# Trunk layer on eight cores: two sum buffers placed elsewhere, the gate chain and the split weights earlier in the engines' orders, convolutions begun on ScalarE

## The chip, the cores and the metric

The kernel runs on 8 NeuronCores of one Trainium2 chip, one program for all of them, each with its own data; no core waits for another. The metric is device time in microseconds (us) of the slowest core. Engines are named as in the profile: PE is TensorE's matmuls, PEld its weight loads, DVE is VectorE, ACT is ScalarE, POOL is GpSimd, SP is SyncE, which issues most transfers.

## The reference

One transformer-like layer in fp32: 512 latent tokens with 256 context tokens before them, width 2048. Cut to what the change touches:

```
mod  = silu(c) @ w_ada + b_ada              # six rows of 2048: shift, scale, gate, twice
z    = modulate(x, mod, 0) @ w_in           # columns: q 512, kv 256, rotary key 64, u 1024, v, o, gates
c_kv = rms_norm(z[kv], g_kv);  c_q = rms_norm(z[q], g_q)
u    = silu(dwconv3(z[u], conv_w) + conv_b) # three taps over the tokens
gates= z[gates] + b_gate                    # log_sigmoid, running sums and running maxima over the tokens
y    = [attention(c_q, c_kv, rotary key), mlstm(u, v, gates) * sigmoid(o)] @ w_out
x    = layer_norm(alpha*x + mod*y);  x = layer_norm(alpha*x + mod*conv_ffn(modulate(x, mod, 3)))
```

## The kernel before

The time falls into four parts. In the **opening** (0 to about 165 us) SP streams the shift and scale columns of `w_ada` (32 blocks `wada`), PE multiplies them, and the modulated input is written as a high and a low part, `hT_hi` and `hT_lo` (16 tiles of 128 rows). The **projection part** (to about 458 us) computes z. After it come **attention and mLSTM** (to about 630 us) and the output projection with the **FFN**, fed by a stream of 148 blocks of 1 MB.

The projection part is a list `UNITS` of 56 units; the weights of each are one block `raw` of 512 KB, `io["z_w"][n]`. A **split** unit (`early` 0 to 9 but 6 and 7; `u`) computes 128 columns for all 768 tokens in three passes of two matmuls: ACT copies the block to `w_hi` (`hi_part`, L714), DVE subtracts to get `w_lo` (`lo_part`, L1022), and PE does 48 matmuls (L1492, L1494 for `early`; L1534, L1535 for `u`). Column block c of u takes two such units, (u,c,0) and (u,c,1), over half of the rows each. A **narrow** unit (q, o, nope, rope, uk; L1553, L1571, L1588, L1603) reads its block as it is. This text calls unit n simply n: 8 and 9 are the last early units (`EARLY0`, `EARLY1`), 10 to 15 are q, 16 is (u,1,0) (`U1`), and from there a u unit is followed by one or two narrow ones: u are 16, 18, 21, 23, 26, 29, 31, 34, 37, 39, 42, 45, 47 and 50; 51 to 55 are rope and uk.

Three buffers hold `raw` blocks (`RAWS`), so SP may fetch block n when unit n-3 has let go of its own: a narrow one when PE is done with it, a split one when DVE has made its `w_lo`. SP issues in the order of the list. Before block 23 it waits for the gate chain (`gates_ready`) to send a row to memory (L523).

Everything on ACT and DVE is written out by unit: a loop over n, in which each engine does what is tabled for n and then goes on. So an instruction that waits holds up all that stands behind it. In the loop of DVE stand:

- `SPLIT_AHEAD` (L128): at which unit the two parts of a coming block are made, for most blocks b at b-2;
- `DVE_ADA` (L139 to L153): the other four rows of `w_ada` in 96 blocks `dve_w` of 512 KB, which POOL fetches into five buffers and DVE multiplies and adds (L1115 for the first of 16, L1118 for the others). POOL fetches block m when block m-5 has been used. Blocks 3 and 4, and so all behind them, wait for the kv norm (`normed`, L626): their buffers lie over `sq_kv`, the squares of the kv columns;
- `norm` (L1124), the rms norm of kv, and `gate_step` (L1068), eight steps of the gates' running sums and maxima, made in turn at units 17, 18 and 19; they need `soft` from ACT (L797 to L799), which needs the biased gates (L1196);
- `convolve(c)` (L1133): for two parts, middle tap and bias (L1146), left tap (L1149), right tap (L1152), six instructions; it follows (u,c,1).

PE sums each 16 finished `dve_w` products with four matmuls (L1610, `SUM_AT`).

In the opening SP fetches blocks 0 to 6 beside the `wada` blocks (`FETCH_BESIDE`, L133), then block 7, then waits until PE has used all 32 `wada` blocks, sends for `kr_rot`, and only then fetches block 8.

## Time and profile before

| what | value |
|---|---|
| median of 3 runs | 1133.28 us (1132.48 to 1134.01) |
| the profiled execution's own time | 1140.84 us |
| its span, slowest core (core 2) | 1139.3 us; the cores from 1118.6 to 1139.3 |
| PE busy | 901.6 us, 79% |
| DVE busy | 630.5 us, 55% |
| ACT busy | 365.9 us, 32% |
| POOL busy | 230.8 us, 20% |
| moved by DMA | 315.7 MB, mean 277 GB/s |

A busy share is an average over the four parts, which have different limits. PE waits inside the projection part are found with the view of waits for a window of time; where a resource is short is found with the view of windows, one stretch at a time.

### The profile page before, as it was taken

What the parts mean: (1) busy time and instruction counts of PE and PEld (TensorE: products, weight loads), DVE (VectorE), ACT (ScalarE), POOL (GpSimd) and SP (SyncE); (2) the same over time, 40 slices, a digit from 0 to 9 for tenths busy, and PEclk for the clock granted to TensorE, in tenths of its full rate; (3) what the DMA queues carried; (4) which work ended last, traced back from release to release, by engine and by line L of the source; (5) the groups of instructions that cost most, each with busy time, mean ns of one, the idle gap of its engine ahead of it and who ended that gap; (6) DMA issues with size and microseconds to landing.
All of it is one profiled execution on the core that took longest, in us unless ns stands there. A gap on an engine that the chain in (4) does not pass through costs nothing.

```text
span 1139.3 us, 12571 instructions; the slowest of 8 cores (1118.6 to 1139.3 us)
## 1 busy us (share of the span) xinstructions
PE 901.6 (79%) x4292; PEld 560.7 (49%) x4292; DVE 630.5 (55%) x616; ACT 365.9 (32%) x383; POOL 230.8 (20%) x217
## 2 busy tenths in 40 slices
PE   3488889818978785979999869698899898876765
PEld 0155555515755675456687534455555555522211
...
GB/s 262 339 323 322 327 151 114 171 179 289 322 276 310 339 293 285 316 237 218 99 199 311 267 310 231 112 298 341 336 328 345 333 337 338 342 332 337 343 333 142
DMA packets 60414, 315.72 MB, mean 277 GB/s; under 512 B 7217, under 2 KB 7865, under 8 KB 36015
## 3 DMA queue, kind: packets, MB, share of 16 engines
...
q8 instruction: 36, 0.59, 0.2%
q14 instruction: 27, 0.22, 0.1%
...
## 4 chain that ended last, share of the span: by engine, by line
PE 43%; DMA 30%; DVE 15%; issue 6%; ACT 4%; POOL 1%; DVEq 0%; SPq 0%; POOLq 0%; ACTq 0%
PE ps L1880 14%; DMA ring<-stream 12%; DMA wada<-ada 8%; DVE ring_lo L1344 6%; DMA dve_w<-ada 4%; DMA raw<-z_w 4%; PE ps L1494 3%; DVE dve_acc L1118 3%; ACT s_hi L919 3%; PE ps L1535 2%; PE ps L1864 2%; PE ps L1509 2%; PE ps L1984 2%; PE ps L1492 2%; PE ps L1534 1%
## 5 line engine op out<-in xcount | busy, mean ns | idle before, releaser
L1344 DVE TENSOR_TENSOR ring_lo<-ring,s_hi 128x2048 fp32r<-128x2048 f32 (+1 forms) x107 | 259.2, 2450 | 66.5 <-ACT s_hi L919 66.5
L919 ACT ACTIVATE s_hi<-ring 128x2048 fp32r<-128x2048 f32 (+1 forms) x107 | 197.5, 1862 | 93.6 <-PE ps L1880 74.2
L1880 PE MATMUL ps<-s_hi,x_st 128*128 128x512 f32 (+1 forms) x352 | 143.2, 412 | 33.2 <-DVE ring_lo L1344 32.8
L1880 PE MATMUL ps<-ring_lo,x_st 128*64 128x512 f32 (+1 forms) x352 | 138.1, 403 | 0.0
L1118 DVE SCALAR_TENSOR_TENSOR dve_acc<-dve_w,cT_s,dve_acc 128x1024 f32<-128x1024 f32 x90 | 115.4, 1282 | 40.8 <-DMA dve_w<-ada 36.2
L629 POOL DMA_DIRECT2D dve_w<-ada x96 | 50.8, 530 | 394.4 <-DVE dve_acc L1118 180.5
L1984 PE MATMUL ps<-ring,h_all 128*64 128x512 f32 x352 | 85.3, 611 | 38.8 <-DMA ring<-stream 37.7
L1022 DVE TENSOR_TENSOR w_lo<-raw,w_hi 128x1024 fp32r<-128x1024 f32 x22 | 26.9, 1221 | 157.1 <-ACT w_hi L714 149.8
L1880 PEld LDWEIGHTS ps<-s_hi,x_st 128*128 128x128 f32 (+1 forms) x352 | 58.6, 167 | 80.9 <-issue 54.2
L1509 PE MATMUL ps<-wada,cpad 128*32 128x512 f32 x256 | 45.2, 785 | 45.5 <-DMA wada<-ada 45.5
L1534 PE MATMUL ps<-hT_hi,w_hi 128*128 128x256 f32 x112 | 35.2, 314 | 51.0 <-DVE w_lo L1022 50.9
L1390 DVE TENSOR_TENSOR down_sb<-ps,gate 128x512 f32<-128x512 f32 x2 | 1.4, 692 | 133.1 <-PE ps L1984 133.1
L1984 PEld LDWEIGHTS ps<-ring,h_all 128*64 128x64 f32 x352 | 25.6, 138 | 96.3 <-issue 96.1
L1880 PE MATMUL ps<-s_hi,x_lo 128*66 128x512 f32 x176 | 71.1, 404 | 0.0
L1880 PEld LDWEIGHTS ps<-ring_lo,x_st 128*64 128x64 f32 (+1 forms) x352 | 48.8, 139 | 24.8 <-issue 1.6
L714 ACT ACTIVATE w_hi<-raw 128x1024 fp32r<-128x1024 f32 x22 | 23.2, 1055 | 106.2 <-DMA raw<-z_w 104.7
L1534 PEld LDWEIGHTS ps<-hT_hi,w_hi 128*128 128x128 f32 x112 | 22.5, 201 | 58.5 <-issue 58.4
L647 POOL TENSOR_TENSOR conv<-gT,vecs 128x256 f32<-128x256 f32 x11 | 24.6, 2238 | 126.5 <-ACT gT L966 126.5
L1535 PE MATMUL ps<-hT_hi,w_hi 128*128 128x512 f32 x112 | 46.3, 414 | 0.0
L1535 PE MATMUL ps<-hT_hi,w_lo 128*128 128x512 f32 x112 | 46.1, 412 | 0.0
L1535 PE MATMUL ps<-hT_lo,w_hi 128*128 128x512 f32 x112 | 45.9, 410 | 0.0
L1553 PE MATMUL ps<-raw,h_own 128*66 128x512 f32 x96 | 44.2, 595 | 1.2 <-DMA raw<-z_w 1.1
...
## 6 DMA issues: line engine op xcount, KB each, us to landing
ring<-stream SPq DMA_DIRECT2D x148, 1024.0 KB, 18.7
...
```

The source lines that it names most:

```text
L629: pool.dma_start(dve_w[m % ADA_SLOTS][:], io["ada25"][i, k]).then_inc(dve_w_in[m % ADA_SLOTS], 16)
L919: nc.scalar.activation(s_hi[:, n % HI, cols], ring[SLOT_OF[n]][:, cols], ACT.Copy).then_inc(s_hi_ready, 1)
L1022: nc.vector.tensor_tensor(w_lo[:, s % 2, :], raw[:, n % RAWS, :], w_hi[:, s % 2, :].bitcast(F32), ALU.subtract).then_inc(lo_ready, 1)
L1118: nc.vector.scalar_tensor_tensor(acc[:], w[:], cT[:, k:k + 1], acc[:], ALU.mult, ALU.add)\
L1344: nc.vector.tensor_tensor(ring_lo[SLOT_OF[n]][:, cols], ring[SLOT_OF[n]][:, cols], s_hi[:, n % HI, cols].bitcast(F32), ALU.subtract).then_ ...
L1494: mm = nc.tensor.matmul(ps[:, 2 * p + i, :], lhs, hh[:, kt, CTX:TOK], start=first, stop=last)
L1509: mm = nc.tensor.matmul(ps[32 * k:32 * k + 32, 6, :], cpad[:, 4 * s + k, :], wada[:, s, k, :], start=(s == 0), stop=(s == 3))
L1534: nc.tensor.matmul(ps[:, 2 + x, 0:CTX], lhs, hh[:, kt, 0:CTX], start=first, stop=last)
L1535: mm = nc.tensor.matmul(ps[:, x, :], lhs, hh[:, kt, CTX:TOK], start=first, stop=last)
L1553: mm = nc.tensor.matmul(ps[0:NT, bank, :], h_own[:, flat(kt, NT)], raw[:, n % RAWS, e * 512:(e + 1) * 512], start=(kt == 0), stop=(kt == K ...
L1880: mm = nc.tensor.matmul(dst[0:rows, :], lhs, w[:, cols], start=first and p == 0, stop=last and p == len(stationary) - 1)
L1984: mm = nc.tensor.matmul(ps[r * OWN:(r + 1) * OWN, c, :], h_all[:, f, :], ring[SLOT_OF[n]][:, cols], start=(f == 0), stop=(f == FC - 1))
```

## The change

It does seven things.

1. The squares of kv go to two buffers, `sq_kv[0]` at 131 and `sq_kv[1]` at 199; `rms_kv` and `kr_tmp` go to 172, under an accumulator that is first used later. `z_sq` goes to a PSUM bank. Blocks 3 and 4 of `dve_w` then wait only for the last `hT_lo` tile (`h_lo_ready`).
2. `DVE_ADA` begins at unit 9 with five blocks and spreads the rest so that fewer are left for later units.
3. `SPLIT_AHEAD` is b-3 for most blocks.
4. The gates' bias is added at unit 12, ACT makes `soft` at 13, the eight gate steps stand at units 14, 15 and 16.
5. `begin_conv(c)` on ACT makes the middle tap and bias; DVE's `convolve` keeps four instructions.
6. At a unit in `SPLIT_AHEAD` two `dve_w` blocks at most stand ahead of the split, the others behind it.
7. SP fetches blocks 7 and 8 in the last round of the opening, without waiting for the 32 `wada` blocks; `kr_rot` comes after block 9.

```diff
-SPLIT_AHEAD = {max(a, b - RAWS + 1): b for a, b in zip([EARLY1] + U_SPLITS, U_SPLITS)}
+SPLIT_AHEAD = {max(a, b - RAWS): b for a, b in zip([EARLY1] + U_SPLITS, U_SPLITS)}
...
-FETCH_BESIDE = {1: [0, 1], 2: [2], 3: [3], 4: [4], 5: [5], 6: [6]}
+FETCH_BESIDE = {1: [0, 1], 2: [2], 3: [3], 4: [4], 5: [5], 6: [6], 7: [7, 8]}
...
-_share = {("u", 0): 4.2, ("u", 1): 3.0, ("q", 0): 1.0, ("q", 1): 1.0}
-_weight = [_share.get((u[0], u[2]), 1.7) if n > EARLY1 + 3 else 0.0 for n, u in enumerate(UNITS)]
+_first = {EARLY1: 5, EARLY1 + 1: 2, EARLY1 + 2: 2, EARLY1 + 3: 2, EARLY1 + 4: 2, EARLY1 + 5: 1, EARLY1 + 6: 1, U1: 2}
+_share = {("u", 0): 4.1, ("u", 1): 2.7}
...
-    kr_tmp = at("kr_tmp", [ROPE, LAT], 131)
+    kr_tmp = at("kr_tmp", [ROPE, LAT], 172)
...
-    sq_kv = at("sq_kv", [P, KVK, TOK], 164)
-    rms_kv = at("rms_kv", [P, TOK], 170)
+    sq_kv = [at("sq_kv0", [P, TOK], 131), at("sq_kv1", [P, TOK], 199)]
+    rms_kv = at("rms_kv", [P, TOK], 172)
...
                 elif m == 3:
-                    pool.wait_ge(normed, 2)
+                    pool.wait_ge(h_lo_ready, KT)
...
+            def begin_conv(c):
+                n = UNITS.index(("u", c, 1)) if c else EARLY1
+                act.wait_ge(split_done, split_index(n) + 1)
+                if c == 1:
+                    act.wait_ge(normed, 2)
+                elif c == 2:
+                    act.wait_ge(arow_sent, 16)
+                    act.wait_ge(cols_turned, 1)
+                for src, dst, m in conv_parts(c):
+                    last = nc.scalar.activation(dst, src, ACT.Identity, scale=vec(V_MLW + UK + c), bias=vec(V_MLB + c))
+                last.then_inc(conv_begun, 1)
...
+                if kind == "u" and half == 1:
+                    begin_conv(c)
-                if n == U1 + 1:
+                if n == EARLY1 + 4:
 
                     act.wait_ge(biased, 1)
...
             def convolve(c):
-                n = UNITS.index(("u", c, 1)) if c else EARLY1
-                dve.wait_ge(split_done, split_index(n) + 1)
...
+                dve.wait_ge(conv_begun, c + 1)
+                parts = conv_parts(c)
                 w = [vec(V_MLW + UK * i + c) for i in range(3)]
-                for src, dst, m in parts:
-                    last = nc.vector.tensor_scalar(dst, src, w[1], vec(V_MLB + c), ALU.mult, ALU.add)
-                own_chain.after(last)
...
             for n in range(EARLY1, NU):
-                if n in SPLIT_AHEAD:
-                    lo_part(SPLIT_AHEAD[n])
...
+                tiles = DVE_ADA.get(n, [])
+                if n == EARLY1:
+                    add_tiles(tiles)
+                    tiles = []
+                elif n in SPLIT_AHEAD:
+                    add_tiles(tiles[:2])
+                    tiles = tiles[2:]
+                if n in SPLIT_AHEAD:
+                    lo_part(SPLIT_AHEAD[n])
+                add_tiles(tiles)
...
-                if n > U1:
-                    while step < min(8, 3 * (n - U1)):
+                if n > EARLY1 + 4:
+                    while step < min(8, 3 * (n - EARLY1 - 4)):
                         gate_step(step)
```

What moves, as the two built programs list it. Line numbers are each program's own: after the change L1045 is the `w_lo` subtraction, L1138 and L1141 are the `dve_w` products, L1161 and L1164 the convolution's left and right taps, L1106 to L1124 the gate steps.

DVE, from the last `hT_lo` tile of the opening on, before:

```order
L1033 TENSOR_TENSOR hT_lo<-xmod,hT_hi 128x768
L1146 TENSOR_SCALAR uT<-ps,vecs 128x256
L1146 TENSOR_SCALAR uT<-ps,vecs 128x512
L1149 SCALAR_TENSOR_TENSOR uT<-ps,vecs,uT 128x255
L1149 SCALAR_TENSOR_TENSOR uT<-ps,vecs,uT 128x511
L1152 SCALAR_TENSOR_TENSOR uT<-ps,vecs,uT 128x255
L1152 SCALAR_TENSOR_TENSOR uT<-ps,vecs,uT 128x511
L1188 TENSOR_TENSOR kr_tmp<-ps,kr_rot_s 64x512
L1189 TENSOR_TENSOR krg<-krg,kr_rot_s 64x512
L1190 TENSOR_TENSOR krg<-krg,kr_tmp 64x512
L1115 TENSOR_SCALAR dve_acc_97<-dve_w_88,cT_s 128x1024
L1022 TENSOR_TENSOR w_lo<-raw,w_hi 128x1024
```

and with the change:

```order
L1056 TENSOR_TENSOR hT_lo<-xmod,hT_hi 128x768
L1138 TENSOR_SCALAR dve_acc_97<-dve_w_88,cT_s 128x1024
L1141 SCALAR_TENSOR_TENSOR dve_acc_97<-dve_w_89,cT_s,dve_acc_97 128x1024
L1141 SCALAR_TENSOR_TENSOR dve_acc_97<-dve_w_90,cT_s,dve_acc_97 128x1024
L1141 SCALAR_TENSOR_TENSOR dve_acc_97<-dve_w_91,cT_s,dve_acc_97 128x1024
L1141 SCALAR_TENSOR_TENSOR dve_acc_97<-dve_w_92,cT_s,dve_acc_97 128x1024
L1161 SCALAR_TENSOR_TENSOR uT<-ps,vecs,uT 128x255
L1161 SCALAR_TENSOR_TENSOR uT<-ps,vecs,uT 128x511
L1164 SCALAR_TENSOR_TENSOR uT<-ps,vecs,uT 128x255
L1164 SCALAR_TENSOR_TENSOR uT<-ps,vecs,uT 128x511
L1141 SCALAR_TENSOR_TENSOR dve_acc_97<-dve_w_88,cT_s,dve_acc_97 128x1024
L1141 SCALAR_TENSOR_TENSOR dve_acc_97<-dve_w_89,cT_s,dve_acc_97 128x1024
```

Five products now stand right behind the opening, four more behind the first convolution, which has lost two instructions.

DVE, up to the `w_lo` of unit 21 (its last row before; the ninth row after, whose first row is the `w_lo` of unit 18), before:

```order
L1146 TENSOR_SCALAR uT<-ps,vecs 128x512
L1149 SCALAR_TENSOR_TENSOR uT<-ps,vecs,uT 128x255
L1149 SCALAR_TENSOR_TENSOR uT<-ps,vecs,uT 128x511
L1152 SCALAR_TENSOR_TENSOR uT<-ps,vecs,uT 128x255
L1152 SCALAR_TENSOR_TENSOR uT<-ps,vecs,uT 128x511
L1083 TENSOR_TENSOR gi<-gi,soft 4x2x512
L1084 TENSOR_TENSOR gi<-gi,soft 4x255
L1085 TENSOR_TENSOR gi<-gi,soft 4x255
L1087 TENSOR_REDUCE ginit<-gi 4x2
L1089 TENSOR_TENSOR ginit<-ginit,soft 4x1 x2
L1095 SCALAR_TENSOR_TENSOR gf<-gi,ginit 4x512
L1022 TENSOR_TENSOR w_lo<-raw,w_hi 128x1024
```

and with the change:

```order
L1045 TENSOR_TENSOR w_lo<-raw,w_hi 128x1024
L1118 SCALAR_TENSOR_TENSOR gf<-gi,ginit 4x512
L1122 TENSOR_TENSOR soft<-gf,soft 4x2x512
L1123 TENSOR_SCALAR soft<-soft 4x2x512
L1124 TENSOR_SCALAR gf<-gf 4x2x512
L1141 SCALAR_TENSOR_TENSOR dve_acc_98<-dve_w_90,cT_s,dve_acc_98 128x1024
L1141 SCALAR_TENSOR_TENSOR dve_acc_98<-dve_w_91,cT_s,dve_acc_98 128x1024
L1141 SCALAR_TENSOR_TENSOR dve_acc_98<-dve_w_92,cT_s,dve_acc_98 128x1024
L1045 TENSOR_TENSOR w_lo<-raw,w_hi 128x1024
L1141 SCALAR_TENSOR_TENSOR dve_acc_98<-dve_w_88,cT_s,dve_acc_98 128x1024
L1161 SCALAR_TENSOR_TENSOR uT<-ps,vecs,uT 128x255
L1161 SCALAR_TENSOR_TENSOR uT<-ps,vecs,uT 128x511
```

The convolution of (u,1) stood ahead of this `w_lo` and now stands behind it; the gate chain is finished ahead of it.

SP, at the end of the opening, before (`wada` blocks of the last round first):

```order
L485 DMA wada<-ada 128x2048 [waits ada_used] x4
L479 DMA raw<-z_w 128x1024 [waits lo_ready]
L500 DMA mod_row_99<-bias 4x512
L500 DMA mod_row_100<-bias 4x512
L513 DMA kr_rot_s<-kr_rot 64x1088 [waits ada_used]
L479 DMA raw<-z_w 128x1024 [waits lo_ready]
L479 DMA raw<-z_w 128x1024 [waits whole_done] x2
```

and with the change:

```order
L491 DMA wada<-ada 128x2048 [waits ada_used] x4
L485 DMA raw<-z_w 128x1024 [waits lo_ready] x2
L485 DMA raw<-z_w 128x1024 [waits whole_done]
L506 DMA mod_row_99<-bias 4x512
L506 DMA mod_row_100<-bias 4x512
L519 DMA kr_rot_s<-kr_rot 64x1088 [waits ada_used]
L485 DMA raw<-z_w 128x1024 [waits whole_done]
```

Block 8 is asked for right behind the last `wada` blocks and no longer behind `kr_rot`.

## Rows read from the trace of the kernel before

**Rows 1.** Waits of every engine, 165 to 262 us: total, times, longest.

```profile
POOL dve_w L629 <- DVE zkv L1130: 61.9, 1, 61.9
PE ps L1534 <- DVE w_lo L1022: 30.0, 1, 30.0
```

**Rows 2.** Timeline of PE: start, duration, line, idle before. Unit starts; the last row: attention.

```profile
200.60 0.36 PE L1534 MATMUL ps<-hT_hi,w_hi 128*128 128x256 f32 x1
...
252.99 0.55 PE L1534 MATMUL ps<-hT_hi,w_hi 128*128 128x256 f32 x1 [29.96 <-DVE w_lo L1022]
...
285.16 0.55 PE L1534 MATMUL ps<-hT_hi,w_hi 128*128 128x256 f32 x1 [4.25 <-DVE w_lo L1022]
...
422.57 0.39 PE L1534 MATMUL ps<-hT_hi,w_hi 128*128 128x256 f32 x1
...
457.92 0.38 PE L1696 MATMUL ps<-ident,zkv 128*128 128x128 f32 x2
```

**Rows 3.** Windows: busy PE, PEld, DVE, ACT, POOL (instructions), granted clock, DMA share, GB/s.

```profile
223.00:253.00 30.00, 0.04 (x2) 0.04 (x1) 23.94 (x28) 0.00 (x0) 4.31 (x9) 0.54 0.65 213
285.00:422.00 137.00, 117.54 (x587) 87.30 (x588) 96.29 (x96) 20.82 (x25) 30.07 (x57) 0.93 0.92 306
800.00:900.00 100.00, 91.42 (x420) 57.21 (x419) 81.53 (x36) 72.28 (x56) 48.81 (x29) 1.00 1.00 335
```

**Rows 4.** Timelines of SP, ACT, PE and DVE around the end of the opening.

```profile
152.65 18.30 SPq L479 DMA_DIRECT2D raw<-z_w  x5
...
160.04 1.06 ACT L714 ACTIVATE w_hi<-raw 128x1024 fp32r<-128x1024 f32 x1 [7.37 <-DMA raw<-z_w]
...
166.45 0.36 PE L1492 MATMUL ps<-hT_hi,w_hi 128*128 128x256 f32 x1 [3.72 <-DVE hT_lo L1033]
...
170.74 0.96 DVE L1033 TENSOR_TENSOR hT_lo<-xmod,hT_hi 128x768 fp32r<-128x768 f32 x1 [0.19 <-ACT hT_hi L706]
```

**Rows 5.** Groups of instructions by form, whole span: busy us, mean ns.

```profile
L1118 DVE SCALAR_TENSOR_TENSOR dve_acc<-dve_w,cT_s,dve_acc 128x1024 f32<-128x1024 f32 x90 | 115.4, 1282 | 40.8 <-DMA dve_w<-ada 36.2 <-DVE soft L1080 0.2 <-DVE dve_acc L1118 0.2
...
L1022 DVE TENSOR_TENSOR w_lo<-raw,w_hi 128x1024 fp32r<-128x1024 f32 x22 | 26.9, 1221 | 157.1 <-ACT w_hi L714 149.8 <-PE ps L1535 7.1 <-DVE gf L1095 0.2
...
L1610 PE MATMUL ps<-dve_acc,pick_s 128*4 128x512 f32 x32 | 14.9, 592 | 3.2 <-DVE dve_acc L1118 3.2
...
L1146 DVE TENSOR_SCALAR uT<-ps,vecs 128x512 f32<-128x512 f32 x8 | 6.4, 802 | 0.0
```

**Rows 6.** Windows, columns as in rows 3, around single steps of DVE, ACT and PE.

```profile
185.90:191.70 5.80, 5.80 (x14) 1.62 (x13) 5.39 (x10) 1.48 (x1) 0.00 (x0) 1.00 0.56 158
201.50:203.80 2.30, 2.30 (x15) 2.02 (x14) 2.30 (x6) 1.32 (x2) 0.00 (x0) 1.00 0.69 210
207.90:215.10 7.20, 7.20 (x37) 5.35 (x37) 6.90 (x3) 6.20 (x5) 0.00 (x0) 1.00 0.39 129
208.30:214.40 6.10, 6.10 (x31) 4.38 (x30) 6.00 (x3) 5.79 (x5) 0.00 (x0) 1.00 0.35 107
233.50:239.30 5.80, 0.00 (x0) 0.00 (x0) 5.44 (x6) 0.00 (x0) 0.53 (x1) 0.50 0.75 303
247.00:251.50 4.50, 0.00 (x0) 0.00 (x0) 4.07 (x8) 0.00 (x0) 0.00 (x0) 0.50 0.21 83
252.90:263.00 10.10, 10.01 (x50) 8.62 (x51) 7.30 (x7) 2.31 (x6) 1.58 (x3) 0.85 0.54 168
301.10:309.90 8.80, 8.80 (x52) 7.60 (x52) 1.72 (x2) 1.06 (x1) 1.05 (x2) 1.00 0.98 339
```

**Rows 7.** Waits of PE, 262 to 422 us.

```profile
PE ps L1534 <- DVE w_lo L1022: 20.9, 5, 6.7
PE ps L1610 <- DVE dve_acc L1118: 3.2, 2, 2.6
```

**Rows 8.** Waits of PE, 422 to 460 us.

```profile
PE ps L1588 <- DVE qr L1211: 9.8, 2, 8.4
```

**Rows 9.** Transfers of raw blocks, 200 to 450 us.

```profile
DMA to landing us min/median/max: 3.7/6.9/11.3
```

More of the change, by code:

```diff
@@ L144 @@
 DVE_ADA = {}
-_share = {("u", 0): 4.2, ("u", 1): 3.0, ("q", 0): 1.0, ("q", 1): 1.0}
-_weight = [_share.get((u[0], u[2]), 1.7) if n > EARLY1 + 3 else 0.0 for n, u in enumerate(UNITS)]
+_first = {EARLY1: 5, EARLY1 + 1: 2, EARLY1 + 2: 2, EARLY1 + 3: 2, EARLY1 + 4: 2, EARLY1 + 5: 1, EARLY1 + 6: 1, U1: 2}
+_share = {("u", 0): 4.1, ("u", 1): 2.7}
+_fixed = IN_STREAM * KT - sum(_first.values())
+_weight = [_share.get((u[0], u[2]), 1.3) if n > U1 else 0.0 for n, u in enumerate(UNITS)]
+_weight = [_first.get(n, w * _fixed / sum(_weight)) for n, w in enumerate(_weight)]
 _m = 0
@@ L449, in raw_freed, with conv_parts @@
                 eng.wait_ge(whole_done, whole_index(m) + 1)
-    def chunk_index(n):
-        return split_index(n) // 2
+    def conv_parts(c):
+        x = (c - 1) % 2
+        in_ctx, in_lat = (ps[:, 2 + x, 0:CTX], ps[:, x, :]) if c else (ps[:, 5, CTX:2 * CTX], ps[:, 3, :])
+        return [(in_ctx, uT[:, c, 0:CTX], CTX), (in_lat, uT[:, c, CTX:TOK], LAT)]
     def pieces(n):
@@ L752, in _ @@
                     keep_wide(zkv[:, 0, :], n, 1)
+                    act.wait_ge(z_kept, 2)
+                    nc.scalar.activation(sq_kv[0][:], zkv[:, 0, :], ACT.Square)
                 elif n == EARLY1:
@@ L756, in _ @@
                     act.wait_ge(z_kept, 1 + KVK)
[L757 to L758 removed]
+                    nc.scalar.activation(sq_kv[1][:], zkv[:, 1, :], ACT.Square).then_inc(z_kept, 1)
+                    begin_conv(0)
                 elif n == U1:
@@ L777, in _ @@
                     act.wait_ge(whole_done, whole_index(n) + 1)
-                    own_chain.after(nc.scalar.activation(z_sq[:], ps[0:NT, 6, :], ACT.Square, accum_out=stat[0:NT, 40:41]))
+                    own_chain.after(nc.scalar.activation(ps[0:NT, 7, :], ps[0:NT, 6, :], ACT.Square, accum_out=stat[0:NT, 40:41]))
                     nc.scalar.activation(stat[0:NT, 41:42], stat[0:NT, 40:41], ACT.Sqrt, bias=eps[0:NT, :],
@@ L1168, in keep_mod_row5, with add_tiles @@
                 nc.vector.tensor_tensor(mod_row5[:], ps[0:4, 2, :], mod_row[1][:], ALU.add).then_inc(row_ready, 1)
+            def add_tiles(tiles):
+                for i, k in tiles:
+                    m = i * KT + k
+                    add_ada(m, dve_w[m % ADA_SLOTS], dve_w_in[m % ADA_SLOTS], m // ADA_SLOTS + 1)
             step = 0
             for n in range(EARLY1, NU):
-                if n in SPLIT_AHEAD:
-                    lo_part(SPLIT_AHEAD[n])
                 kind, c, half = UNITS[n]
@@ L1178, in _ @@
                     norm(1, zkv, KVK, V_GKV, rms_kv, TOK)
-                for i, k in DVE_ADA.get(n, []):
-                    m = i * KT + k
-                    add_ada(m, dve_w[m % ADA_SLOTS], dve_w_in[m % ADA_SLOTS], m // ADA_SLOTS + 1)
+                tiles = DVE_ADA.get(n, [])
[8 more added lines that the diff above has]
+                add_tiles(tiles)
                 if n == EARLY1:
@@ L1190, in _ @@
                     nc.vector.tensor_tensor(kl, kl, kr_tmp[:], ALU.add).then_inc(kr_ready, 1)
-                elif (kind, c, half) == ("q", 3, 0):
+                elif n == EARLY1 + 3:
                     dve.wait_ge(gate_in, 64)
```

23 lines of the change are left out of this document (6 added, 17 removed).

## The prediction

> **What bounds the kernel now.** I went from the page to the view of waits, then window by window. The change touches the projection part, from unit 16 at 200.6 us to the first matmul of attention at 457.9 [rows 2]. The views show three things there.
>
> First, one long wait. PE stands still for 29.96 us until unit 21's `w_lo` is there [rows 1, 2]; in that window DVE is busy for 23.9 of 30 us and DMA moves 213 GB/s [rows 3]. So DVE is not slow, it is late: POOL waited 61.9 us for the kv norm before it fetched `dve_w` block 3 [rows 1], and those blocks and the gate chain stand ahead of this `w_lo` in DVE's order.
>
> Second, shorter waits of the same kind: 20.9 us in five for `w_lo` and 3.2 us in two for the sums, up to 422 us [rows 7], then 9.8 us in two for DVE's rope steps [rows 8]. The 20.9 includes the 4.25 us ahead of unit 26 [rows 2].
>
> Third, a floor under them. From 285 to 422 us PE is busy for 117.5 of 137 us while DMA is at share 0.92 and 306 GB/s; with share 1.00 it moves 335 [rows 3]. Once the waits shrink, DMA is next.
>
> **The change, part by part.** Times are those of the profiled execution. The clock column tells its part: the window over the long wait has 0.54, one right after it, around unit 21, has 0.85 and lasts 10.0 us of PE; a unit with no wait before it has 1.00 and takes 8.8 [rows 3, 6]. So removing a long wait also gives back 1.2 us in the next unit.
>
> *Block 8 fetched sooner.* SP asks for it at 152.65, behind `kr_rot`; ACT waits for it 7.37 us, to 160.04, and PE waits 3.72 us for `hT_lo` [rows 4]. With it in place ACT and DVE go on as soon as the last `wada` products are turned, some 7 us sooner, more than PE's wait, so PE gains the whole **3.7 us**. `kr_rot` comes later on SP, behind block 9, but is needed only after unit 11, over 20 us on: nothing. The last `hT_lo` tile, now at 170.7 [rows 4], comes near 164.5, and POOL may then fetch blocks 3 and 4 instead of at about 215.
>
> *DVE up to unit 16.* Convolution 0 is ready for DVE at about 184.1: its input 3.7 us sooner, and on ACT first the second square and the two operations priced below, an estimate of 1.9 us together (before, DVE began at 185.98, some 0.1 behind ACT's copy of the input [rows 6]). Then DVE does the rest of the convolution and the key's rotation, 5.4 us before and 1.3 less now; eight products where there was one, at 1.28 us; the gate bias, 2.3; one `w_lo`, 1.2 [rows 5, 6]. That is 4.1 + 10.4 + 2.3 + 1.2 = 18.0 and some 0.3 between them: `w_lo` of 16 at 202.4. PE would be ready near 197 (200.6 less 3.7). So unit 16 starts at 202.5 and not 200.6: the first 3.7 us are spent, and **1.9 us** more are lost.
>
> *Middle taps on ACT.* On DVE the longer of the two takes 0.80 us [rows 5]; the pair is about 1.3. I price ACT's pair the same, as its engine is idle in these windows except for short operations (2.3 of 10.1 us around unit 21 [rows 6]). It puts up to 1.1 us ahead of DVE's part, which is still shorter, so neither gain nor loss: bounds 0 to 1 us for each of eight. The Trainium skill (ScalarE: Activation LUTs, "Rules for kernel authors") speaks against it: multiply and add belong on VectorE. By the same page's "What ACT_TABLE_LOAD costs" an ACTIVATE with two pointer operands takes some 0.37 us plus 0.83 ns an element, an estimate of 1.4 us for the pair; the sum would be 0.1 us worse a column block.
>
> *The gate chain before unit 18.* Behind that `w_lo` DVE now has: one product 1.3, a wait for `soft` of about 0.8 (ACT starts it after the bias, near 198.5, and takes 5.9 as before), gate steps 0 to 2 5.8, one product 1.3, steps 3 to 5 4.5, the norm 7.2, two products 2.1 (the first of 16 is short), one `w_lo` 1.2 [rows 5, 6]: 24.2 us, so unit 18's `w_lo` is ready at 226.6. PE is through 16 and 17 at 202.5 + 8.8 + 1.9, plus a wait of 1 us for the kv root, near 214.3. It waits **12.3 us**, a new wait. Unit 18 then takes 10.0, units 19 and 20 with a turn 4.0: unit 21 starts at 240.8 instead of 252.99. DVE does gate steps 6 and 7 (4.0), three products and the next `w_lo` by 236, ahead of PE. Of the 30 us, 12.2 are gained.
>
> *Units 21 to 26.* Before, 32.2 us. The waits of 0.6 and 4.25 go, since a `w_lo` no longer stands behind a convolution; the slow start goes (1.2); the second sum is now in this stretch, four matmuls of 0.59 us that overlap a little [rows 5], 1.9 in all, with a wait of some 0.9 for its last product. 32.2 - 4.9 - 1.2 + 1.9 + 0.9 = 28.9: unit 26 at 269.7, **15.5 us** sooner.
>
> *Units 26 to 50.* Before, 137.4 us. PE alone needs 137.4 - 16.7 - 2.6 (the waits but those before 26) - 3.6 (three slow starts) - 1.9 (the sum) = 112.6. DMA has 24 `raw` and 53 `dve_w` blocks of 0.524 MB to bring, 40.4 MB: at 335 GB/s [rows 3] **120.6 us**, at the 306 of before 132. I take 120.6: in the 8.8 us of an undisturbed unit it had share 0.98 and 339 GB/s [rows 6]. The Trainium skill (DMA: Bandwidth & Descriptors, "Where 436 GB/s comes from") gives about 358 GB/s a core when both cores of a pair stream, which would make it 113 us, level with PE, and the end 8 us sooner; nothing in the rows reaches that. Unit 50 starts at 390.3, against 422.57.
>
> *The end.* Before, 35.3 us, 9.8 of it waits for rope steps [rows 8] behind a DVE that was late with products. DVE has fewer left and two operations less ahead of them; bounds 0 and 8.4, I take 5. The part ends at 390.3 + 30.3 = 420.6, **37.3 us** sooner. POOL's later fetches and SP's first stream blocks hang on units and products, so they move with it, and attention starts from the same state.
>
> **The sum.** 3.7 - 5.6 + 14.1 + 3.3 + 16.8 + 5.0 = 37.3, where -5.6 is 16's delay and 14.1 is the stretch 16 to 21 (52.4 to 38.3). The profile has 1139.3 us of span in 1140.84 of time; its span would be 1102.0. That execution was 7.6 us over the median; from 1133.3 the same 37.3 give **1096**.
>
> **The rivals.**
>
> *PE is the bound* and transfers hide fully: 26 to 50 takes 113 and the end gains 8.4 rather than 5. That is 11 us more, 1085. For it, 339 GB/s beside a busy PE [rows 6]; against it, a share near 1.00 already in that window. Chance 0.18.
>
> *DMA as wasteful as before.* Raw blocks and `dve_w` blocks meet, 26 to 50 takes 132 as at 306 GB/s, and the tail gives nothing: 16 us less gained, 1112. For it, 0.92 is what 137 us of such mixed traffic reached [rows 3]; POOL asks for a block only when DVE has used one, and DVE now stands waiting for a raw block with products behind it. Chance 0.22.
>
> *Slower: the split made too soon.* At unit b-3 DVE now waits for block b, which is asked for when b-3 ends. PE has 8.8 + 1.9 = 10.7 us of other work in the shortest case (four of thirteen) and about 12.4 in the others; the copy, the subtraction and their hand-over take 2.7 behind the landing. So a raw block may take 8.0 and 9.7 us. Before, the median was 6.9, the longest 11.3 [rows 9]. At 13 us PE would lose 4 x 5.0 + 9 x 3.3 = 50 us, for a time of 1146; from 12 us on, 37 us, all is eaten. The median would have to grow by three quarters while DMA has less to do in each stretch. Chance 0.04.
>
> *It doesn't do what it says:* the 30 us only move, since DVE's work is the same and merely reordered; 18 waits that long instead of 12, and only the opening is gained, 1130 or so. Against it, DVE's products no longer start at 215 but near 165. Chance 0.03.
>
> **How the numbers follow.** The forecast has 0.53: 1096, by itself 1088 to 1104. With the rivals' 1085 and 1112 and the unknown prices (0 to 1 us for each ACT pair, 0 to 8.4 for the tail) the range is 1079 to 1114: of the slower rival, of the fourth and of the tails of the others about 2 in 10 are left out. A change of under 0.2%, 2.3 us, can't be told from none. Faster by more 0.94, within 0.02, slower 0.04.
>
> **What would show it.** In the profile of the changed kernel: no wait of PE for `hT_lo` near 166; unit 16 near 202.5; no wait of 30 us, but one of about 12 ahead of 18; 21 near 241, 26 near 270, 50 near 390; DMA share from 26 to 50 at 0.97 or more and around 335 GB/s; attention from 421. If 26 to 50 still takes over 130 us at share 0.92, the step on DMA was wrong; if 18 does not wait, the one on the gate chain; if times behind 460 us shift by another amount, the one that all else moves with it.

## The result and the profile after

The changed kernel takes 1117.57 us (median of 4 runs, 1113.76 to 1142.04) against 1133.64 for the kernel before; the ratio is **0.985, 95% interval 0.981 to 0.988**. On three other chips, where the same two kernels ran again below, it is 0.977, 0.977 and 0.979, each plus or minus 0.005 or less. So the change is worth 17 to 27 us. The forecast was 1096, 37 us less than before. The profiled execution has 1113.76 us and a span of 1112.1. Runs like that of 1142.04 us, in which one die is longer at a lower clock, are left out of the ratios, the means and every comparison, which leaves 1113.76 to 1119.41 here.

First the cores of the changed kernel, span and granted clock:

```profile
core 2: 1092.7 us, clock 0.946
core 4: 1112.1 us, clock 0.915
core 5: 1104.6 us, clock 0.925
```

Core 4 ends last here and in the other two runs compared. The prediction had walked through core 2, then the slowest; it is now the fastest, so both are shown. The timeline of PE on core 2, at the marks of [rows 2]: units 16, 18, 21, 26, 50 and attention.

```profile
193.86 0.36 PE L1552 MATMUL ps<-hT_hi,w_hi 128*128 128x256 f32 x1 [4.38 <-DVE w_lo L1045]
...
219.37 0.56 PE L1552 MATMUL ps<-hT_hi,w_hi 128*128 128x256 f32 x1 [12.11 <-DVE w_lo L1045]
...
233.57 0.68 PE L1552 MATMUL ps<-hT_hi,w_hi 128*128 128x256 f32 x1
...
266.88 0.68 PE L1552 MATMUL ps<-hT_hi,w_hi 128*128 128x256 f32 x1
...
385.76 0.39 PE L1552 MATMUL ps<-hT_hi,w_hi 128*128 128x256 f32 x1
...
416.59 0.49 PE L1714 MATMUL ps<-ident,zkv 128*128 128x128 f32 x3
```

And on core 4, units 21, 26, 50 and attention:

```profile
239.41 0.79 PE L1552 MATMUL ps<-hT_hi,w_hi 128*128 128x256 f32 x1
...
274.44 0.79 PE L1552 MATMUL ps<-hT_hi,w_hi 128*128 128x256 f32 x1
...
403.14 0.38 PE L1552 MATMUL ps<-hT_hi,w_hi 128*128 128x256 f32 x1
...
434.62 0.60 PE L1714 MATMUL ps<-ident,zkv 128*128 128x128 f32 x4
```

The wait of 30 us [rows 1] is gone, and one of 12.11 us stands ahead of unit 18, as forecast (12.3). On core 2 every mark comes 3 to 9 us ahead of the forecast. PE's waits from 150 to 435 us on that core (total, times, longest):

```profile
PE ps L1552 <- DVE w_lo L1045: 20.5, 5, 12.1
PE ps L1606 <- DVE qr L1233: 6.0, 2, 4.7
PE ps L1628 <- DVE dve_acc L1141: 4.3, 1, 4.3
```

The 4.3 us is the wait at the second sum of `dve_w` products, which the prediction had at 0.9. The timelines of ACT, DVE and PE show what it waits for:

```profile
258.15 1.06 ACT L720 ACTIVATE w_hi<-raw 128x1024 fp32r<-128x1024 f32 x1 [14.87 <-DMA raw<-z_w]
...
259.38 1.22 DVE L1045 TENSOR_TENSOR w_lo<-raw,w_hi 128x1024 fp32r<-128x1024 f32 x1 [8.66 <-ACT w_hi L720]
260.52 1.28 DVE L1141 SCALAR_TENSOR_TENSOR dve_acc<-dve_w,cT_s,dve_acc 128x1024 f32<-128x1024 f32 x1
...
262.05 3.27 PE L1628 MATMUL ps<-dve_acc,pick_s 128*4 128x512 f32 x4 [4.33 <-DVE dve_acc L1141]
```

The last product of the sum stands on DVE behind a `w_lo`, and that waits 8.66 us for a raw block which has only just landed. The windows of core 2 and then core 4 (columns as in [rows 3]):

```profile
223.00:253.00 30.00, 30.00 (x157) 22.18 (x157) 23.03 (x23) 8.65 (x12) 7.39 (x14) 0.97 0.84 272
200.00:240.00 40.00, 26.64 (x123) 19.96 (x123) 35.39 (x36) 11.18 (x15) 5.28 (x10) 0.83 0.56 189
270.00:394.00 124.00, 116.92 (x621) 88.61 (x620) 86.73 (x86) 26.24 (x34) 28.36 (x54) 0.99 0.98 328
```

```profile
270.00:394.00 124.00, 120.32 (x533) 86.99 (x532) 82.15 (x81) 22.60 (x30) 26.36 (x51) 0.83 0.92 300
```

What to see: from 200 to 240 us DVE is busy for 35.4 of 40 us and DMA is half idle; after that DMA is full on core 2. On core 4 the granted clock is 0.83 in the mean of the window, between the levels of 1.2 and 2.4 GHz; most of its `u` units take 9.8 to 10.2 us, against 8.6 to 8.9 on core 2, and the DMA share is 0.92 instead of 0.98.

Since cores differ by up to 19 us, means over the eight cores of a profiled execution are compared from here on ("behind it" is the time from there to PE's last matmul):

```
start of unit        16     18     21     26     50   attention   behind it
before             197.3  207.1  247.8  280.7  418.1    449.8       667.6
after              198.1  222.8  237.1  270.4  394.5    425.8       665.4
```

Last the ledger of bytes: the DMA view of core 3, unit 26 to unit 50, of the kernel before and then of the changed one.

```profile
DMA packets 11805, 42.97 MB, mean 311 GB/s; under 512 B 1325, under 2 KB 1325, under 8 KB 11798
```

```profile
DMA packets 10653, 38.81 MB, mean 315 GB/s; under 512 B 1187, under 2 KB 1187, under 8 KB 10647
```

The rate has hardly moved. In the mean of the cores 42.6 MB passed at 310 GB/s before (303 to 315 on single cores) and 38.9 MB at 313 after (299 to 326). The stretch is shorter because some 4 MB of it (eight blocks on core 3, seven in the mean) now move earlier, when the queue used to be half idle: at 310 GB/s the 3.7 MB of the mean are 12.0 of the 13.3 us gained. From 165 us to attention the same view has 75.34 MB at 264 GB/s before and 75.32 MB at 287 after.

### The profile page after: what moved, and what is told of

Read it like the earlier page. It is cut to its first block, busy times and chain, and to the rows that moved or that the text cites. A ratio compares the mean times of both kernels' runs of the same rounds, so it can differ in the third digit from the quotient of the medians.

```text
span 1112.1 us, 12573 instructions; the slowest of 8 cores (1092.7 to 1112.1 us)
## 1 busy us (share of the span) xinstructions
PE 919.3 (83%) x4292; PEld 571.4 (51%) x4292; DVE 621.7 (56%) x600; ACT 377.0 (34%) x401; POOL 232.4 (21%) x217
## 4 chain that ended last, share of the span: by engine, by line
PE 49%; DMA 29%; DVE 11%; issue 5%; ACT 4%; POOL 1%; SPq 0%; DVEq 0%; POOLq 0%; ACTq 0%
DMA ring<-stream 14%; PE ps L1898 14%; DMA wada<-ada 8%; DVE ring_lo L1362 5%; PE ps L1553 5%; PE ps L1512 3%; DMA dve_w<-ada 3%; ACT s_hi L942 3%; PE ps L1571 3%; PE ps L1552 2%; DMA raw<-z_w 2%; PE ps L1527 2%; PE ps L1882 2%; PE ps L1510 2%; DVE dve_acc L1141 2%
## 5 line engine op out<-in xcount | busy, mean ns | idle before, releaser
L1362 DVE TENSOR_TENSOR ring_lo<-ring,s_hi 128x2048 fp32r<-128x2048 f32 (+1 forms) x107 | 261.9, 2475 | 60.7 <-ACT s_hi L942 60.5
L1898 PE MATMUL ps<-s_hi,x_st 128*128 128x512 f32 (+1 forms) x352 | 143.9, 414 | 34.6 <-DVE ring_lo L1362 34.4
L1141 DVE SCALAR_TENSOR_TENSOR dve_acc<-dve_w,cT_s,dve_acc 128x1024 f32<-128x1024 f32 x90 | 115.3, 1281 | 26.8 <-DMA dve_w<-ada 22.1
L1045 DVE TENSOR_TENSOR w_lo<-raw,w_hi 128x1024 fp32r<-128x1024 f32 x22 | 26.9, 1224 | 160.3 <-ACT w_hi L720 160.3
L1552 PE MATMUL ps<-hT_hi,w_hi 128*128 128x256 f32 x112 | 37.7, 336 | 22.7 <-DVE w_lo L1045 22.7
L1571 PE MATMUL ps<-raw,h_own 128*66 128x512 f32 x96 | 51.5, 674 | 1.1 <-DMA raw<-z_w 1.1
L1553 PE MATMUL ps<-hT_hi,w_hi 128*128 128x512 f32 x112 | 49.0, 438 | 0.0
L1553 PE MATMUL ps<-hT_hi,w_lo 128*128 128x512 f32 x112 | 48.7, 435 | 0.0
L1553 PE MATMUL ps<-hT_lo,w_hi 128*128 128x512 f32 x112 | 48.7, 434 | 0.0
L1141 DVE SCALAR_TENSOR_TENSOR dve_acc<-late_w,cT_s,dve_acc 128x1024 f32<-128x1024 f32 x30 | 38.4, 1281 | 7.6 <-DMA late_w<-ada 5.8
```

What stands on the lines that cost most here:

```text
L1045: nc.vector.tensor_tensor(w_lo[:, s % 2, :], raw[:, n % RAWS, :], w_hi[:, s % 2, :].bitcast(F32), ALU.subtract).then_inc(lo_ready, 1)
L1141: nc.vector.scalar_tensor_tensor(acc[:], w[:], cT[:, k:k + 1], acc[:], ALU.mult, ALU.add)\
L1362: nc.vector.tensor_tensor(ring_lo[SLOT_OF[n]][:, cols], ring[SLOT_OF[n]][:, cols], s_hi[:, n % HI, cols].bitcast(F32), ALU.subtract).then_ ...
L1552: nc.tensor.matmul(ps[:, 2 + x, 0:CTX], lhs, hh[:, kt, 0:CTX], start=first, stop=last)
L1553: mm = nc.tensor.matmul(ps[:, x, :], lhs, hh[:, kt, CTX:TOK], start=first, stop=last)
L1571: mm = nc.tensor.matmul(ps[0:NT, bank, :], h_own[:, flat(kt, NT)], raw[:, n % RAWS, e * 512:(e + 1) * 512], start=(kt == 0), stop=(kt == K ...
```

## The experiments

Theories: **the ledger** (DMA is full from about 240 us; what counts is how many bytes are left by then), **crowding** (raw blocks land late beside `dve_w` blocks), and **the clock** (cores at 0.80 set the time). Sixteen programs ran, four to a chip. Chips differ by 1%, so a ratio is compared inside its set. On chip B the changed kernel itself did not run; its four are compared with each other, and their marks with the changed kernel's on the other chips. "Cores" is the mean span of all cores over the timed runs compared.

```
                        ratio to before          cores   unit 18   26     50    attention
chip A  same_again          0.977 (.974 to .981)  1104.2  224.2  271.7  395.5   426.5
        gates_at_before     0.978 (.974 to .983)  1103.5  218.1  269.9  393.1   424.0
        split_at_before     0.983 (.978 to .988)  1108.5  225.6  271.3  396.9   428.1
        few_bytes           0.957 (.954 to .961)  1084.4  223.1  263.8  374.1   405.1
chip B  six_columns_in_8    0.982 (.978 to .986)  1093.4  220.6  265.5  385.4   417.4
        third_ahead         0.981 (.977 to .985)  1096.3  222.3  265.9  391.6   422.8
        products_at_before  0.992 (.989 to .994)  1112.0  224.4  266.3  408.1   438.9
        root_on_act         0.982 (.976 to .987)  1098.2  216.4  264.4  391.7   424.5
chip C  same_third_time     0.977 (.972 to .982)  1104.1  224.6  270.7  393.8   424.8
        block8_late         0.982 (.978 to .987)  1109.0  227.6  274.0  397.8   428.9
        conv_on_dve         0.984 (.980 to .989)  1110.0  225.4  272.5  399.7   430.9
        less_on_dve         0.971 (.965 to .977)  1096.9  219.5  260.3  386.3   417.5
chip D  same_fourth_time    0.979 (.975 to .983)  1105.8  224.0  271.0  394.6   425.6
        third_ahead_2       0.974 (.972 to .976)  1102.2  224.9  266.4  393.3   424.6
        root_on_act_2       0.981 (.976 to .986)  1103.7  219.5  267.7  393.7   425.0
        four_in_flight      0.989 (.986 to .991)  1116.2  226.3  271.5  402.0   433.7
```

**The changed kernel again** (three times, no edit).

> The changed kernel as it is, once more, to see which core ends last and at what granted clock. First theory (the order of work goes as it was walked through, and what is missing is TensorE running at a lower clock on some cores once its waits are gone): time 1114 to 1120 us; one or two cores have a granted clock near 0.80 between 250 and 360 us of the span and are the ones that end last, while the others stand at 0.95 or more there; their attention part begins 6 to 10 us later than the median core's. Second theory (transfers of raw and dve_w blocks get in each other's way): time the same, but the cores that end last are not those with the low clock, and they wait 10 us or more for raw blocks between 250 and 400 us.

No core of this profile stood near 0.80, the time was the same 1114 us, and 26 to 50 took 121 to 127 us. So in this execution the low clock is not what is missing: the clock theory fell as a general cause. Nor did the second theory's sign appear on PE: on cores 4 and 2, which end last, it waits 10 and 13 us for `w_lo` and sums between 250 and 400 us. Ahead of these waits, though, DVE there waits 34 and 36 us for the `w_hi` of raw blocks.

> The changed kernel as it is, as the measure for the three that run beside it on the same chip, since the kernel before takes 1129 to 1141 us on different chips. Expected 0.977 to 0.985 of the kernel before. Whether some cores stand at a granted clock near 0.80 from 240 to 390 us: in those, by the runs so far, 26 to 50 takes 127 to 129 us and no DMA share over 0.96 is needed; in the others 121 to 126.

> The changed kernel as the measure on this chip for the three beside it: 0.976 to 0.985 of the kernel before; mean of the cores' spans 24 to 26 us below that of the kernel before where no core stands near 0.80.

Both as expected, without a core near 0.80.

**Fewer bytes**, the run that tells most:

```
-                pool.dma_start(dve_w[m % ADA_SLOTS][:], io["ada25"][i, k])
+                w = ADA if m < ADA_SLOTS else P
+                pool.dma_start(dve_w[m % ADA_SLOTS][:, 0:w], io["ada25"][i, k][:, 0:w])
```

> The changed kernel with only the first 128 of 1024 columns of each dve_w block fetched from block 5 on (so the modulation rows are computed from blocks that are mostly stale; the work on every engine stays the same, the bytes of these 91 blocks fall from 47.7 MB to 6.0 MB). First theory (DMA bounds 26 to 50 on the cores at full clock, and a low granted clock bounds the others): on the cores at full clock 26 to 50 falls from 123 to 113 or 114 us, PE's need; on a core at clock 0.80 it stays near 128. The time falls by 0 to 6 us, to 1111 to 1117. Second theory (transfers in each other's way are all that is missing): 26 to 50 falls to 113 on every core, DVE's waits for raw blocks vanish, and the time falls by 10 to 16 us, to 1101 to 1107.

Unit 26 to 50 took 110.2 to 110.4 us on every core and attention began 21 us sooner: transfers were the bound. The time, 1091.5 us, fell by more than either theory had. Unit 18 began only 1 us sooner: ahead of it they are not. On core 0:

```profile
264.00:374.00 110.00, 109.16 (x590) 82.71 (x589) 87.18 (x87) 26.61 (x34) 28.02 (x53) 1.00 0.46 147
```

PE is busy for 109 of 110 us, which is its own need (the prediction had 112.6). The part behind unit 50 stayed at 31.0 us even so: its length is PE's and the rope steps', not DMA's.

With `6 * P` instead of `P`:

> The changed kernel with the first 768 of 1024 columns of each dve_w block fetched from block 5 on (a quarter of each block is stale, all engines do the same work; 11.9 MB less are moved). First theory, the ledger: from about 240 us on DMA is full (share 0.97 at 322 GB/s) and the end of the projection part is the bytes over that rate, down to a floor of PE's own need. The 73 blocks used from unit 18 on are 9.6 MB less, 29 us at 322 GB/s, more than the 23 us that the fewest bytes gave; so nearly all 23 us show: time 17 to 23 us below the changed kernel, 26 to 50 within 2 us of 110.4. Second theory, crowding: a raw block lands late in proportion to what is under way beside it, so a quarter of the bytes gives 11.9 / 41.7 of the 23 us: 5 to 8 us below, 26 to 50 near 120.

Between the two: on cores at full clock 26 to 50 took 115 to 121 us (mean of the six 117.1). And cores 4 and 5, at 0.81, took 127 and 129 with no DMA bound at all. Cores 0 and 4:

```profile
270.00:394.00 124.00, 116.19 (x633) 88.19 (x632) 88.95 (x90) 27.56 (x36) 27.98 (x52) 0.99 0.87 274
```

```profile
270.00:394.00 124.00, 123.37 (x573) 92.47 (x572) 83.23 (x82) 26.36 (x34) 27.36 (x51) 0.81 0.80 265
```

So the clock theory holds after all for the chips where it shows: at 0.81 PE itself needs about 127 us there. These two cores ended last (1108.8 and 1106.8 us, the other six 1083 to 1098), which is why the kernel's time hardly shows the bytes taken away. What holds the six at 117 with a DMA share of 0.87 is not settled; DVE on core 0 stands 23.6 us at `w_lo` there for `w_hi` of raw blocks, and products queue behind it.

**Fewer blocks in flight**, against crowding:

```
-                    pool.wait_ge(dve_ada_done, m - ADA_SLOTS + 1)
+                    pool.wait_ge(dve_ada_done, m - ADA_SLOTS + 2)
```

> The changed kernel with POOL holding each dve_w block back until one more product is done, so that at most four blocks instead of five are held or under way; bytes and all work are the same. Theory of a full DMA (the rate alone counts, 322 GB/s at share 0.97): fewer under way can't help; raw blocks land sooner but dve_w blocks come later, DVE waits for them instead, time 0 to 6 us above the changed kernel. Theory of crowding (raw blocks land late, 7.5 us against 4.2 with the fewest bytes, because five dve_w blocks stand beside them): raw blocks land in 6 to 6.8 us, PE's waits from 266 to 392 us shrink by half, time 3 to 6 us below.

Mean span 10 us longer, more than either theory had, and raw blocks landed only 0.2 us sooner (7.2 against 7.4, medians on core 1, 270 to 390 us). DVE's waits on core 0, 266 to 392 us:

```profile
DVE dve_acc L1141 <- DMA dve_w<-ada: 28.9, 19, 3.6
DVE w_lo L1045 <- ACT w_hi L720: 11.8, 3, 7.6
```

In the changed kernel on that chip the same two waits are 7.1 and 34.4 us: DVE waits less for raw blocks and more for `dve_w`. Crowding is out as a thing to be cured by holding blocks back. The fifth block, by this reading, is the store that keeps DMA going while DVE, in its fixed order, waits for something else: the rate fell from 318 to 304 GB/s (274 to 394 us, mean of the cores).

**Products at their old units** (the old table and POOL's old wait):

```
-_share = {("u", 0): 4.1, ("u", 1): 2.7}
+_share = {("u", 0): 4.2, ("u", 1): 3.0, ("q", 0): 1.0, ("q", 1): 1.0}
...
-_weight = [_share.get((u[0], u[2]), 1.3) if n > U1 else 0.0 for n, u in enumerate(UNITS)]
-_weight = [_first.get(n, w * _fixed / sum(_weight)) for n, w in enumerate(_weight)]
+_weight = [_share.get((u[0], u[2]), 1.7) if n > EARLY1 + 3 else 0.0 for n, u in enumerate(UNITS)]
...
-                    pool.wait_ge(h_lo_ready, KT)
+                    pool.wait_ge(normed, 2)
```

> The changed kernel with the products back at the units they had before (3 instead of 15 by unit 16, 20 instead of 24 by the end of 20), and with them POOL's wait for the kv norm before block 3. First theory, the ledger: DMA stands idle again up to about 215 us, 12 blocks more, 6.3 MB or 19.5 us at 322 GB/s, remain for the full stretch; attention begins 12 to 20 us later than in the changed kernel, time 12 to 20 us above it. Second theory (the gain comes from the splits, the gate chain and the convolutions, and the products' places only make room): 2 to 8 us above it.

Attention began 13 us later than in the four profiles of the changed kernel, and the ratio is 0.992 where the other three of the set have 0.981 to 0.982. POOL and PE on core 0, 150 to 400 and 190 to 400 us:

```profile
POOL dve_w L634 <- DVE zkv L1152: 65.5, 1, 65.5
```

```profile
PE ps L1551 <- DVE w_lo L1044: 24.2, 5, 19.0
```

Unit 26 was reached at 266.3, sooner than in the changed kernel; the whole loss lies between 26 and 50, 141.8 us instead of 124. There 44.9 MB had to pass instead of 38.9, at 317 GB/s (means of the cores): the 12 blocks of the first theory. Six cores of this profile stood at a granted clock of 0.79 to 0.87 in that stretch, but cores 6 and 7, at 0.92 to 0.93, took as long (140.5 and 141.3 us), so the clock is not the cause. Core 6:

```profile
274.00:394.00 120.00, 100.23 (x500) 74.35 (x500) 83.88 (x81) 24.77 (x33) 26.92 (x51) 0.94 0.97 320
```

That is the ledger: more blocks were left. This part of the change carries about half of its gain, 13 of 24 us at attention.

**The gate chain at its old units**:

```
-                if n == EARLY1 + 4:
+                if n == U1 + 1:
...
-                elif n == U1 + 1:
+                elif n == U1 + 3:
...
-                elif n == EARLY1 + 3:
+                elif n == EARLY1 + 5:
...
-                if n > EARLY1 + 4:
-                    while step < min(8, 3 * (n - EARLY1 - 4)):
+                if n > U1:
+                    while step < min(8, 3 * (n - U1)):
```

> The changed kernel with the gate bias, the softplus and the gate chain back at the units they had before (14, 17 and from 17 on). First theory (the chain is a fixed 20 us or so of DVE that PE must wait for somewhere; where it stands counts less than that the products have been spread): the 12 us wait ahead of unit 18 shrinks to under 3 us, one of 8 to 12 us appears ahead of unit 21 or 23, attention begins within 4 us of the changed kernel, and the time is within 5 us of it. Second theory (placing the chain sooner is what turned the 30 us wait into 12): PE waits 20 us or more ahead of unit 21 and the time is 8 to 12 us higher, 1125 to 1130.

The wait ahead of 18 fell to 6.3 us and not to under 3, unit 21 came 6 us sooner, unit 23 only 0.2, and unit 26 1.9. PE waits 2.2 us at most for `w_lo` ahead of 21, 23 or 26, so the wait of 8 to 12 us did not appear there as one wait. Time and mean span are those of the changed kernel. The chain's new place is worth nothing by itself.

**The split at b-2 again**:

```
-SPLIT_AHEAD = {max(a, b - RAWS): b for a, b in zip([EARLY1] + U_SPLITS, U_SPLITS)}
+SPLIT_AHEAD = {max(a, b - RAWS + 1): b for a, b in zip([EARLY1] + U_SPLITS, U_SPLITS)}
```

> The changed kernel with the split weights made at unit b-2 again instead of b-3; nothing else is undone. First theory: this part of the change has carried little, since DVE waits for the raw block at b-3 and would find it there at b-2; PE's waits for w_lo between 240 and 420 us grow by 0 to 8 us, and the time by 0 to 8 us (1116 to 1124). Second theory (the early split stops DVE's products and so the dve_w transfers, which is why 26 to 50 is not at its floor): DVE no longer waits for raw blocks, 26 to 50 takes 119 to 121 us on the cores at full clock instead of 123, and the time is 2 to 4 us lower.

4 us in the mean span, 1.6 at attention, inside the first theory's range. Opposite to the second, since 26 to 50 took 125.5 us instead of 123.8. Unit 16 came 4.2 us later; the wait at the second sum went (21 to 26 in 28.6 us instead of 33.9), and a wait of 2.7 us ahead of 21 came.

**Block 8 not fetched beside the opening**:

```
-FETCH_BESIDE = {1: [0, 1], 2: [2], 3: [3], 4: [4], 5: [5], 6: [6], 7: [7, 8]}
+FETCH_BESIDE = {1: [0, 1], 2: [2], 3: [3], 4: [4], 5: [5], 6: [6]}
```

> The changed kernel without the fetch of blocks 7 and 8 beside the last opening tiles (they are asked for afterwards, as before). By the walk of the prediction: ACT and PE wait again near 160 us, the early part ends 3 to 7 us later, POOL starts blocks 3 and 4 that much later. First theory, the ledger: DMA has the same bytes left and a later start of the full stretch, so 3 to 5 us above the changed kernel. Second theory (DVE is behind by then and takes the delay up, since unit 16 waits for it 5.5 us anyway): 0 to 1.5 us above.

5 us: all of the delay at unit 16 (3.6 us) arrived at attention (4.1).

**Middle taps on DVE again** (with the waits of `begin_conv`, which goes):

```
+                for src, dst, m in parts:
+                    last = nc.vector.tensor_scalar(dst, src, w[1], vec(V_MLB + c), ALU.mult, ALU.add)
+                own_chain.after(last)
```

> The changed kernel with the middle taps of the convolutions on DVE again (eight pairs of 1.3 us). One pair stands in the stretch in which DVE is full (before unit 16), seven in the stretch in which DMA is full and DVE is busy for 70%. First theory, the ledger: only the first costs, 0.5 to 1.5 us above the changed kernel. Second theory (DVE's time counts everywhere): 8 to 10 us above.

6 us, between the two; 4.2 of them from 26 to 50, or 0.6 for each of seven pairs. DMA's rate there fell from 317 to 307 GB/s: what delays DVE's next product leaves the queue short now and then, by this reading.

**A third product ahead of each split**, twice:

```
-                    add_tiles(tiles[:2])
-                    tiles = tiles[2:]
+                    add_tiles(tiles[:3])
+                    tiles = tiles[3:]
```

> The changed kernel with up to three products ahead of each split weight on DVE instead of two, so that the second sum's last product (31) no longer stands behind the w_lo that waits for a raw block. First theory, the ledger: PE's wait of 2 to 6 us at the second sum goes, but the same time comes back as waits for raw blocks before unit 37, since DMA is full in that stretch; the time is within 2 us of the changed kernel. Second theory (that wait is a loss of its own on PE's path): 2 to 5 us below the changed kernel.

> Three products ahead of each split weight, alone, now beside the changed kernel on one chip. Where it ran before, 21 to 26 took 29.5 us instead of 33 and 26 to 50 took 121 to 128. First theory, the ledger: what is gained by 26 comes back by 50, time within 2 us of the changed kernel. Second theory (the wait at the second sum is a loss of its own): 3 to 5 us below. What the runs so far suggest lies between: about half given back, 1.5 to 3 us below.

21 to 26 took 27.4 us instead of 33.5: the wait at the second sum was indeed a loss of some 5 us. 26 to 50 then took 127.0 instead of 123.6, and at attention 1 us was left; mean span 3.6 below, time 0.5% below. Mostly given back, as the ledger says.

**The root on ACT**, twice:

```
-                    nc.scalar.activation(rms_kv[:], ps[:, 4:6, :].rearrange("p a b -> p (a b)")[:, 0:TOK], ACT.Sqrt,
-                                         bias=eps[:], scale=1.0 / KV_LORA).then_inc(root_ready, 1)
+                    own_chain.after(nc.scalar.activation(rms_kv[:], ps[:, 4:6, :].rearrange("p a b -> p (a b)")[:, 0:TOK], ACT.Ln,
+                                                         bias=eps[:], scale=1.0 / KV_LORA))
+                    nc.scalar.activation(rms_kv[:], rms_kv[:], ACT.Exp, scale=-0.5).then_inc(root_ready, 1)
...
-                own_chain.after(nc.vector.reciprocal(rms[:], rms[:]))
```

> The changed kernel with the kv norm's root and reciprocal made on ACT as exp(-ln/2), which takes the 4.95 us reciprocal off DVE between 175 and 225 us and adds about 1 us and the loading of function tables on ACT. First theory, the ledger: in that stretch DVE is full and DMA only 57% busy, so what leaves DVE there starts the full stretch sooner: the wait ahead of unit 18 falls from 12 to 7 to 9 us, attention begins 3 to 5 us sooner, time 3 to 5 us below the changed kernel. Second theory (as with the gate chain moved later, whatever 18 gains is given back before 26): 18 starts 3 to 5 us sooner and attention does not, time within 1.5 us.

> The root and reciprocal on ACT, alone, now beside the changed kernel on one chip. First theory: 18 starts 6 us sooner (5 of DVE, 1 of hand-over) and 3 to 5 us of it reach attention. Second theory: all of it is given back by 26, within 1.5 us. With the third products, the bias and this together the kernel stood 3 us below in time and 7 us in the mean of the cores' spans; so root and third products should add up to about that.

Unit 18 came 4.5 us sooner, attention 0.6; mean span 2 below, time not below. Two of its cores stood at a low clock (`u` units of 9.8 to 10.1 us) and began attention at 434.8 and 430.3, the other six at 422.4 in the mean, 3 us ahead of the changed kernel. In the profile from chip B six cores stood at 0.81 to 0.84 (240 to 390 us). Undecided.

**Root, gate bias and third product together**; to the two edits above comes, on ACT at unit 12, in place of the same on DVE:

```
+                            last = nc.scalar.activation(x[:, d, :], x[:, d, :], ACT.Identity, bias=gbias[:, 2 * d + g:2 * d + g + 1])
+                    last.then_inc(biased, 1)
```

> The changed kernel with three things taken off DVE or out of its way: the root and its reciprocal on ACT (4.95 us), the gate bias on ACT (2.3 us), and the third product ahead of each split weight. First theory, the ledger with a floor from TensorE's clock: unit 18 starts 7 to 9 us sooner, attention 4 to 8 us sooner on cores at full clock and 1 to 5 on those near 0.80; time 2 to 6 us below the changed kernel. Second theory (gained ahead of 18, given back by 26): unit 18 sooner, time within 1.5 us.

The fastest that computes everything: ratio 0.971, mean span 7 us below the changed kernel, attention 7.3 sooner. Unit 26 is reached 10.4 us sooner and 3.1 are given back. The root and the third product by themselves brought 0.6 and 1.0 us at attention; the bias was not tried alone, and why the three bring more than the sum is open. On core 0, windows as before:

```profile
200.00:240.00 40.00, 31.62 (x151) 24.32 (x150) 34.93 (x38) 15.66 (x22) 6.33 (x12) 0.89 0.75 240
274.00:394.00 120.00, 108.93 (x600) 83.15 (x599) 82.13 (x83) 24.64 (x33) 26.43 (x51) 0.99 0.99 324
```

DMA moves 240 GB/s instead of 201 from 200 to 240 us (mean of the cores), and most of the time won there is not asked back later.

## Why the prediction was wrong

The direction was right, and so was the main mechanism: the long wait goes, and then the transfers bound the stretch up to unit 50. But 20 us of the 37 did not come. By its own steps, with means of the eight cores:

- *Block 8, 3.7 us*: shown, 3.6 to 4.1 by undoing it.
- *Unit 16 at 202.5, losing 1.9*: DVE was late as forecast (waits of 4 to 7 us), and 16 came 0.8 us later.
- *The 12.3 us ahead of 18*: 11.9. The term 14.1 for 16 to 21 measured 11.5: the mean core had 50.5 us there before and core 2 52.4, and with the change it took 39.1 instead of 38.3.
- *21 to 26 in 28.9*: **failed**, 33.3. The wait at the second sum was taken as 0.9 us for its product alone. Product 31 stands behind `w_lo` of 26, and this waits for a raw block (8.66 us on core 2, above). With the fewest bytes (27.3), or with one more product ahead of the split (27.4), it is gone.
- *26 to 50 in 120.6 at 335 GB/s*: **mis-sized**, 124.1. That DMA bounds it is shown by few_bytes. But the 335 came from 100 us in another part of the kernel and its support, 339, from 8.8 us of this one; over the whole stretch it is 313 GB/s. The bytes were off the other way: the view has 38.9 MB, not 40.4. The two errors partly cancelled, by luck: its 40.4 MB at 313 GB/s would have made 129 us. And what it read as waste, 306 GB/s, was nearly the full queue already: 310 before against 313 after. The gain of 13.3 us is for the most part 3.7 MB less, not a better rate. The Trainium skill (DMA: Bandwidth & Descriptors, "Where 436 GB/s comes from") has about 358 GB/s a core with both of a pair streaming. No window shown here reached it: this stretch gave 299 to 326 on single cores, that of 800 to 900 us 335 [rows 3].
- *The end, 5.0 us*: **failed**, 0.4. The waits for `qr` were 9.8 us on core 2 only, 4.6 to 8.1 on others; 6.0 were left on every core after, and as much with the fewest bytes. So core 2 had the most to gain there (35.4 to 30.8 us); the mean of the cores had 31.6 before and 31.2 after.
- *Middle taps on ACT, no gain*: wrong in the other direction. The pair takes 0.768 + 0.556 us on ACT, as priced, but undoing it costs 6 us. The Trainium skill (ScalarE: Activation LUTs, "Rules for kernel authors"), by which multiply and add belong on VectorE, is about the one operation's cost; here the trace speaks against following it, as DVE's time is scarce and ACT's is not.
- *The base*: **failed**, and the largest. The 37.3 were worked out on core 2 of one execution, where attention began at 457.9; the mean of the cores was 449.8. Those 8 us are how far the slowest core lay behind the mean, and with the change the slowest still lies behind it, by 8.8 us here (434.6 against 425.8) and by 3.7 to 6.5 on chips A, C and D. The walk priced the waits without this spread, and so counted it as gained. It also took the 37.3 off the median of 1133.3, although it notes that its execution was 7.6 us over that. The mark of 420.6 stands against 425.8 in the mean, 5 us off.

Of the 20 us, 8 are the base, 5 the marks; on chips A, C and D, where the gain was 24 to 27 us, no more than these 13 is missing. The other 7 are open. Cores 4 and 5 lose about as much on this chip: they began attention at 434.6 and 429.8, the other six at 423.6, and at a low granted clock. But the changed kernel is only 2 to 3 us slower here (1115.7, the middle one of the three runs compared, against medians of 1112.7 to 1114.0 on A, C and D), while the kernel before is 5 to 7 us faster (1133.6 against 1138.6 to 1141.1). In the two profiled executions themselves the times lie 27 us apart (1140.84 and 1113.76). So part of the 7 may lie in the timed runs of the kernel before, and no run here separates the two. Rival two (1112) came nearest in time, by the right cause, with a wrong reading of it and partly by luck: DMA was not wasteful but full, and its 132 us from 26 to 50 were 8 too many, which hid the 8 of the base.
